# Two transformer blocks on one core: the last GEMM and norm with tokens on partitions, and five smaller moves of order

### What is the reference?

```python
def first_block(x, p, ...):                       # twice:
    hn = _rmsnorm(h, norm_g[i]);  u = hn @ w_in[i]
    a_val, a_glu, a_z, q, k, v, b_z = jnp.split(u, offs, axis=-1)
    ya = _conformer_conv(a_val, a_glu, ...)       # GLU, 31 taps, layernorm, silu
    ya = ya * jax.nn.silu(a_z)
    yb = _window_attention(q, k, v, bias_band, sink[i]) * jax.nn.silu(b_z)
    h = h + jnp.concatenate([ya, yb], axis=-1) @ w_out[i]
    e = _rmsnorm(p[i] @ w_pe[i], pe_g[i])
    h = h + e * jax.nn.sigmoid(h @ w_pg[i])
    ...
    return _rmsnorm(h, final_g)

def second_block(x, ...):                         # layer 0 "fox", layer 1 "swa"
    p = rmsnorm(x, norm_g[i]) @ w_in              # q, k, v, gate (fox: and log_f)
    # fox: s = q k^T * scale + c_query - c_key, c = cumsum(log_sigmoid(f))
    # swa: causal window of 128 with a sink logit per head
    y = attention(...) * jax.nn.silu(gate)
    x = x + y @ w_out
    ...
    return rmsnorm(x, final_g)                    # final_g_2
```

### What was edited?

- **Start.** PE turns the gains first, then groups 0 and 1 of x; groups 2 and 3 go into slots 3 and 5 of the first chunk (before: group 2 ahead of the first GEMM, group 3 in slot 1). ACT's x_hi and DVE's x_lo of layer 0 read x from PSUM (`x_high`, `x_low`); the copies into h come later. `spread_rs` of layer 0 goes from slot 5 to 6.
- **Queries and z[1].** Three evacuations a layer go ahead of the taps of their hook (`ahead` in place of `after`).
- **Norm sums.** Both `ln_sum` go from slot 1 to 2, `ln_spread` from 5 to 6, in both layers.
- **Fox store.** The store to ck_scratch goes from hook 6 to 5, and the reads of it on SP from ahead of piece 3 to ahead of piece 4.
- **Rows of h.** In the swa layer's first chunk (KV), PE turns h back to rows of tokens: 32 transposes, eight in each of slots 3, 7, 11 and 15 (`turn_rows`), each behind the copies of the eight before. ACT copies them out of PSUM at hooks 1, 3, 5 and 7 (`copy_rows`, 2 copies of 128x512 each) into ROW (the space of glu and cm). The space of h takes final_g_2, spread over all partitions by a DMA of 1 MB ahead of a piece of w_out (`gain_rows`).
- **Last GEMM.** swa_w_out goes to N form. The last piece does token block 0's six matmuls first (`halves`), then block 1's.
- **Tail.** DVE adds rows (`row_add`), ACT squares them with a sum along the free axis (`row_square`), POOL takes the root of 128x1 for each block, DVE multiplies by the gain and by the root, and the stores go in pieces of 512 and 1024 columns on SP and 512 on ACT's queue. The transposes, copies, statistics and sums of the old end are gone.

The diff, cut to its core:

```diff
+        ROW = [b[:, :, :].rearrange("p a s -> p (a s)")[:, 0:D] for b in (glu, cm)]
+        row_gain = h[:, :, :].rearrange("p k s -> p (k s)")[:, 0:D]
...
-                chunk(fox_part(2, g), 0, before={3: lambda: fox_bias(0)} if first else None)
+                chunk(fox_part(2, g), 0, before={4: lambda: fox_bias(0)} if first else None)
...
+            def gain_rows():
+                sp.wait_ge(*t.again("w_used", 9))
+                sp.sem_inc(sems["waited"], 1)
+                sp.dma_start(row_gain, row_to_partitions(final_g_2, P)).then_inc(*t.dma("gain_in"))
+
             for order in (EARLY, LATE):
                 for c in range(2):
-                    chunk(so, c, order)
+                    chunk(so, c, order, before={3: gain_rows} if c and order is EARLY else None)
...
             for b in range(NB):
-                sp.wait_ge(*t.see("out_scaled"))
-                sp.sem_inc(sems["waited"], 1)
-                sp.dma_start(out[0, b * P:(b + 1) * P, :], u[:, b * D:(b + 1) * D]).then_inc(*t.dma("out_done"))
+                for at, end in ((0, CH), (CH, 3 * CH)):
+                    sp.wait_ge(*t.see("out_scaled"))
+                    sp.sem_inc(sems["waited"], 1)
+                    sp.dma_start(out[0, b * P:(b + 1) * P, at:end], ROW[b][:, at:end]).then_inc(*t.dma("out_done"))
...
+                if halves:
+                    for b in range(NB):
+                        for n in range(PK):
+                            k = order * PK + n
+                            for m, (w, xx) in enumerate(((w_hi, xh), (w_lo, xh), (w_hi, xl))):
+                                mm = pe.matmul(acc[:, b * CH:(b + 1) * CH], xx[:, k, b * P:(b + 1) * P],
+                                               w[:, slot, n * CH:(n + 1) * CH], start=False, stop=n == PK - 1 and m == 2,
+                                               skip_group_check=True)
+                        mm.then_inc(*t.inc("w_used" if b else "row_half"))
...
+            turn_gains()
             turn_x(0)()
-            turn_gains()
             turn_x(1)()
-            turn_x(2)()
...
-                chunk("T", A, p0, ready=True, work={15: [stats()]} if l else {1: [turn_x(3)], 10: [turn_consts]})
-                chunk("T", A, p1, work={3: [spread_rs()]} if l else {2: [stats()], 5: [spread_rs()]})
+                chunk("T", A, p0, ready=True, work={15: [stats()]} if l else {3: [turn_x(2)], 5: [turn_x(3)], 10: [turn_consts]})
+                chunk("T", A, p1, work={3: [spread_rs()]} if l else {2: [stats()], 6: [spread_rs()]})
...
-                          work={1: {1: [ln_sum(0)]}, 2: {1: [ln_sum(1)], 5: [ln_spread]}}.get(c))
+                          work={1: {2: [ln_sum(0)]}, 2: {2: [ln_sum(1)], 6: [ln_spread]}}.get(c))
...
+            def turn_rows(g):
+                def go():
+                    if g:
+                        pe.wait_ge(*t.see("rows_copied"))
+                    else:
+                        pe.wait_ge(*t.again("s_free"))
+                        pe.wait_ge(*t.again("t_free"))
+                    for b, dst in enumerate((SB, TB)):
+                        for n in range(4):
+                            mm = pe.transpose(dst[:, n * P:(n + 1) * P], h[:, 4 * g + n, b * P:(b + 1) * P], ident[:, :])
+                    mm.then_inc(*t.inc("rows_turned"))
+                return go
...
+            chunk("KV", A, 0, ready=True, work={3 + 4 * g: [turn_rows(g)] for g in range(4)})
+            chunk("T", A, 1, work={2: [rows_there, stats()], 6: [spread_rs()], 10: [turn_keys]})
...
-            chunk("T", B, 1, ready=True, order=EARLY, pieces=6, end=False, work=work)
-            chunk("T", B, 0, order=EARLY, pieces=6, end=False, work={k - 12: s for k, s in work.items()})
-            chunk("T", B, 1, ready=True, order=LATE, pieces=2, begin=False)
-            chunk("T", B, 0, order=LATE, pieces=2, begin=False)
-            for c in range(2, 4):
-                chunk("T", B, (c + 1) % 2)
-
-            pe.wait_ge(*t.again("gemm_free"))
-            for c in range(4):
-                if c == 3:
-                    stats()()
-                pe.wait_ge(*t.see("h_new"))
-                if c >= 2:
-                    pe.wait_ge(*t.see("out_copied"))
-                for b in range(NB):
-                    for n in range(4):
-                        mm = pe.transpose(G[c % 2][:, b * CH + n * P:b * CH + (n + 1) * P],
-                                          h[:, 4 * c + n, b * P:(b + 1) * P], ident[:, :])
-                mm.then_inc(*t.inc("out_turned"))
+            chunk("N", B, 1, ready=True, order=EARLY, pieces=6, end=False, work=work)
+            chunk("N", B, 0, order=EARLY, pieces=6, end=False, work={k - 12: s for k, s in work.items()})
+            chunk("N", B, 1, ready=True, order=LATE, pieces=2, begin=False)
+            chunk("N", B, 0, order=LATE, pieces=2, begin=False)
+            chunk("N", B, 1)
+            chunk("N", B, 0, halves=True)
...
+            def x_low(g):
+                def go():
+                    dve.wait_ge(*t.see("x_turned"))
+                    for n in range(4):
+                        k = 4 * g + n
+                        if n % 2 == 0:
+                            dve.wait_ge(*t.see("x_rounded", 2))
+                        dve.scalar_tensor_tensor(out=XY[0][1][:, k, :], in0=x_bank(g, n), scalar=gains[:, 0, k:k + 1],
+                                                 in1=XY[0][0][:, k, :].bitcast(F32), op0=ALU.mult,
+                                                 op1=ALU.subtract).then_inc(*t.inc("operand_ready" if n == 3 else "dve_step"))
+                return go
...
+            x_low(0)()
             split()
-            dve.wait_ge(*t.again("gains_done"))
-            low(XY[0], 0, gain_of(0))()
+            x_low(1)()
+            split()
+            x_new(0)()
             x_new(1)()
             split()
-            low(XY[0], 1, gain_of(0))()
-            split()
-
-            tail = {0: [x_new(2)], 1: [low(XY[0], 2, gain_of(0))], 2: [x_new(3)], 3: [low(XY[0], 3, gain_of(0))],
+
+            tail = {1: [x_low(2), x_new(2)], 2: [x_low(3), x_new(3)],
...
-                conv_chunk({0: [evac(p0, keys_values())]}, (2, 3, 3, 4, 4, 3, 3, 3), after={7: [q_in(p1)]})
-                conv_chunk(attention(0), (2, 0, 0, 3, 0, 0, 3, 3), after={7: [q_in(p0)]})
+                conv_chunk({0: [evac(p0, keys_values())]}, (2, 3, 3, 4, 4, 3, 3, 3), ahead={7: [q_in(p1)]})
+                conv_chunk(attention(0), (2, 0, 0, 3, 0, 0, 3, 3), ahead={7: [q_in(p0)]})
...
-                conv_chunk({0: [gated, low_att(1), evac(p1, scaled(z[0]))]}, (1, 3, 4, 4, 4, 4, 4, 4), after={7: [evac(p0, scaled(z[1]))]})
+                conv_chunk({0: [gated, low_att(1), evac(p1, scaled(z[0]))]}, (1, 3, 4, 4, 4, 4, 4, 4), ahead={7: [evac(p0, scaled(z[1]))]})
...
+            def row_add(parity, c, blocks=range(NB), pieces=PIECES, event="gemm_done"):
+                def go():
+                    for b in blocks:
+                        if b == blocks[0]:
+                            dve.wait_ge(*t.see(event, pieces))
+                        d = ROW[b][:, c * CH:(c + 1) * CH]
+                        dve.tensor_tensor(d, d, G[parity][:, b * CH:(b + 1) * CH], ALU.add).then_inc(*t.inc("gemm_free" if b else "row_new"))
+                return go
...
+            def part_var():
+                for i in (0, 2):
+                    dve.tensor_tensor(mx[:, 0, :], den[:, 1, :] if i == 0 else mx[:, 0, :], den[:, i, :], ALU.add).then_inc(*t.inc("dve_step"))
+                    dve.wait_ge(*t.own())
+                dve.tensor_scalar(mx[:, 0, :], mx[:, 0, :], 1.0 / D, EPS, ALU.mult, ALU.add).then_inc(*t.inc("dve_step"))
+
+            def row_var(b):
+                squared(1)
+                dve.wait_ge(*t.own())
+                dve.scalar_tensor_tensor(out=rs[:, S + b:S + b + 1], in0=den[:, 3, b:b + 1], scalar=1.0 / D, in1=mx[:, 0, b:b + 1],
+                                         op0=ALU.mult, op1=ALU.add).then_inc(*t.inc("var_ready"))
...
+            chunk({6: [row_add(1, 0, pieces=14)]})
+            chunk({0: [row_add(0, 1, pieces=2)], 2: [squared, gain_there, row_times(0)], 4: [squared, row_times(1)]})
+            chunk({0: [row_add(1, 2)], 2: [squared, row_times(2)], 3: [part_var]})
+            row_add(0, 3, (0,), 1, "row_half")()
+            row_var(0)
+            row_add(0, 3, (1,))()
+            row_times(3, (0,), "row_done")()
+            row_var(1)
+            row_scale(0)
+            row_times(3, (1,), "row_done")()
+            row_scale(1)
...
+            def x_high(g):
+                def go():
+                    act.wait_ge(*t.see("x_turned"))
+                    for n in range(4):
+                        k = 4 * g + n
+                        f_(XY[0][0][:, k, :], x_bank(g, n), ACT.Copy, "x_rounded", scale=gains[:, 0, k:k + 1])
+                return go
...
+            x_high(0)()
             rounded()
-            h_wait()
```

(32 more changed lines are left out.)

73 lines of the change are left out of this document (35 added, 38 removed).

### What did one profiled run look like?

How to read it: one execution, slowest core, us unless ns; L and a number is a source line. 1 busy time by engine, 2 the same in 40 slices (tenths; PEclk the granted TensorE clock), 3 DMA queues, 4 the chain that set the end, 5 groups by cost and what they waited for, 6 DMA issues and landing times.

```text
span 1865.4 us, 36452 instructions
## 1 busy us (share of the span) xinstructions
PE 1835.5 (98%) x14753; PEld 1757.4 (94%) x14753; DVE 1315.6 (71%) x2097; ACT 900.3 (48%) x1308; POOL 43.4 (2%) x48
## 2 busy tenths in 40 slices
PE   8999999999999999999999999999999999999997
PEld 8999999999999999999999799998989999999997
DVE  6898789876679987888776655555565656665754
ACT  5333664545533355455555253544454444465542
POOL 0000000000000000000000110100100000000000
PEclk9999999999999999999999999999999999999999
DMA  7675555555656654555555666566555565545453
GB/s 221 189 208 164 182 148 179 174 177 184 190 176 205 187 181 135 159 175 192 176 181 166 193 180 193 170 191 181 179 161 156 181 192 162 160 141 151 146 171 103
DMA packets 199109, 324.54 MB, mean 174 GB/s; under 512 B 14703, under 2 KB 66111, under 8 KB 198717
## 3 DMA queue, kind: packets, MB, share of 16 engines
q1 hardware_dynamic: 196653, 320.32, 55.6%
q10 hardware_dynamic: 2320, 2.31, 0.5%
...
## 4 chain that ended last, share of the span: by engine, by line
PE 82%; DVE 14%; ACT 2%; DMA 1%; issue 1%; SPq 0%; POOL 0%; ACTq 0%; DVEq 0%; POOLq 0%
PE g L478 68%; DVE w_lo L874 6%; DVE cacc L1109 5%; PE g L487 5%; PE att L563 2%; PE att L606 2%; PE att L586 2%; ACT w_hi L1448 1%; DMA stage<-in_w_in_dram 1%; DMA stage<-in_fox_w_in_dram 0%; PE att L757 0%; DVE mean L1093 0%; ACT a_hi L1457 0%; PE att L544 0%; DVE kk L895 0%
## 5 line engine op out<-in xcount | busy, mean ns | idle before, releaser
L874 DVE TENSOR_TENSOR w_lo<-stage,w_hi 128x1024 fp32r<-128x1024 f32 x577 | 704.9, 1227 | 459.9 <-ACT w_hi L1448 458.9
L1448 ACT CAST w_hi<-stage 128x1024 fp32r<-128x1024 f32 x577 | 598.2, 1046 | 693.4 <-PE g L478 570.5
L478 PE MATMUL g<-a_hi,w_hi 128*128 128x256 f32 x2496 | 717.0, 287 | 0.0
L478 PE MATMUL g<-a_hi,w_lo 128*128 128x256 f32 x2496 | 706.6, 283 | 0.0
L478 PE MATMUL g<-a_lo,w_hi 128*128 128x256 f32 x2496 | 706.3, 283 | 0.0
L478 PEld LDWEIGHTS g<-a_hi,w_hi 128*128 128x128 f32 x2496 | 479.0, 192 | 12.5 <-issue 11.5
L478 PE MATMUL g<-b_hi,w_hi 128*128 128x256 f32 x1696 | 483.2, 285 | 0.0
L478 PEld LDWEIGHTS g<-a_hi,w_lo 128*128 128x128 f32 x2496 | 479.4, 192 | 1.5 <-issue 1.2
L478 PE MATMUL g<-b_hi,w_lo 128*128 128x256 f32 x1696 | 479.9, 283 | 0.0
L478 PE MATMUL g<-b_lo,w_hi 128*128 128x256 f32 x1696 | 479.8, 283 | 0.0
L478 PEld LDWEIGHTS g<-a_lo,w_hi 128*128 128x128 f32 x2496 | 479.1, 192 | 0.0
...
## 6 DMA issues: line engine op xcount, KB each, us to landing
stage<-in_fox_w_in_dram SPq DMA_DIRECT2D x128, 512.0 KB, 3.8
...
stage<-in_w_in_dram SPq DMA_DIRECT2D x128, 256.0 KB, 3.1
...
```

The costliest lines, as they stand in the source:

```text
L478: mm = pe.matmul(acc[:, j * S:(j + 1) * S], w[:, slot, c0 + j * P:c0 + (j + 1) * P], xx[:, k, :], start=st and m == 0 and j % 2 == 0, stop ...
L874: dve.tensor_tensor(w_lo[:, slot, :], stage[:, slot, :], w_hi[:, slot, :].bitcast(F32), ALU.subtract).then_inc(*t.inc("w_split"))
L1448: act.copy(w_hi[:, slot, :], stage[:, slot, :]).then_inc(*t.inc("w_rounded"))
```

### How long did it take before?

| | |
|---|---|
| median of 3 runs | 1866.77 us (1865.61 to 1867.24) |
| the profiled execution, its own time | 1867.17 us |
| span in its trace | 1865.4 us |
| PE busy | 1835.5 us, 98% of the span, 14753 matmuls |
| DVE busy | 1315.6 us, 71% |
| ACT busy | 900.3 us, 48% |
| POOL busy | 43.4 us, 2% |
| DMA | 324.54 MB, mean 174 GB/s |

### Faster or slower?

The kernel now needs 0.76% less time.

The changed kernel took 1852.68 us (median of 4 runs, 1851.75 to 1853.11) where the kernel before took 1866.95 us beside it: a ratio of 0.9924, 95% interval 0.9907 to 0.9941. The forecast was 1851.7, range 1847 to 1857. The profiled execution took 1852.34 us with a span of 1850.6, so 14.8 us of span went; the sum had said 15.1.

What follows compares the result with a forecast made beforehand. PE's stream was taken to bound the kernel, busy 1835.5 of 1865.4 us. The terms summed to -15.1, from 1867.17 to 1852.1, less 0.4 to the median: 1851.7 us, range 1847 to 1857.

Steps and rivals of the forecast that it cites:

- Start and queries of layer 0: First GEMM through layer 0's queries: start's slack plus an evacuation ending 1.25 us earlier; -1.25 us, bounds -1.3 and +1.0.
- Layer 1's queries: Queries of layer 1: only PE's wait for the evacuation goes; -0.8 us, bounds -0.9 and 0.
- z[1] and sums: Norm region, both layers: evacuation wait of 1.4 us goes, 0.75 a layer stays gained; -1.5 us, bounds 0 and -2.8.
- Fox: Fox layer's first scores: PE's 3.40 us wait and the half clock's 1.64 us both go; -5.0 us, bounds -5.3 and -2.5.
- Transposes: Swa layer's KV chunk: 32 transposes enter PE's stream, four groups at 1.11 us; +4.4 us, bounds +3.3 and +5.5.
- Last GEMM: swa_w_out in N form: 32 pieces at 2.730 us instead of 2.888 in T form; -5.05 us.
- Tail: Behind the last GEMM: 9.5 us to the end where it was 15.4; -5.9 us, bounds -7.5 and -4.3.
- the list: Tail's forecast times from H, the end of block 0's six matmuls in the last piece; new end H + 10.9.
- the formula of the Trainium skill for isolated matmuls: Last GEMM, rival: N/2.4 + 2.5 ns a matmul, so N form gives only 1.0 us; time 1855.8; chance 0.10.
- The late piece in fox: Fox layer, rival: weight piece still late behind the moved reads, 2.5 to 5 us come back; chance 0.09.
- the transposes that wait for ACT: KV chunk, rival: transposes and statistics wait for ACT's copies, 5.0 us at four places; 1871.9, slower; chance 0.03.
- the rival on the start: Start, rival: first GEMM 1 us later, none of the -3.55 ahead of fox stays; 1855.3 or 1856.3; chance 0.09.

### Why was the prediction right, step by step?

The forecast of 1851.7 stands 1.0 us from the median, and no term of it is off by more than 1.0. That the sum of the stages comes out at -14.8 where -15.1 was worked out is in part luck: the transposes cost 0.96 less than forecast, and the last GEMM and layer 0's start gave 0.66 and 0.41 less. The rest of the 1.0 is not in the terms: the 0.4 taken off for the median, and a trace that lies 0.3 below the changed kernel's median. The terms, one by one:

- **Start and queries of layer 0, -1.25.** It measured -0.84: -1.06 from the first statistics to the first scores, and +0.22 ahead of them, where the pace of the first matmuls moves more than that from run to run. The queries are worth the 0.96 that undoing them takes back; the 0.45 of slack that was added for the start is not there, and the start takes 0.33 back in stage B. The reason given, that DVE's queue sets the pace there, holds at another point than named: a split at 146.43.
- **Layer 1's queries, -0.8.** Measured -1.00; undone, +0.76.
- **z[1] and sums, -1.5.** Measured -0.50 and -0.85. The step that only a part of the wait can stay was right: the forecast new wait of some 0.7 us at the convolution's half is the row `PE g L489 <- issue`, 0.6 in each layer. What it did not part is which move pays: 0.25 a layer is the evacuation's place and 0.6 the slots'. Layer 0 has 0.33 less than that by the new start.
- **Fox, -5.0.** Measured -4.78, and undone 4.4 without the wait for POOL that is not the moves'. Both prices were right, wait and clock. Named wrongly is what is late next: it said the weight piece, with a cover of 4 us. The weight piece did have that cover: its split ended at 1046.7 and PE came to it at 1051.1, behind the second scores. Next late was DVE's maximum at the second scores, because POOL's addition of the sums held up DVE's split. That cost 0.45 us in the changed kernel and up to 1.6 in others. The same hold was inside the wait of 3.40 before: there the split ahead of the evacuation in kk took 2.03 us beside POOL's addition where 1.22 is usual. The chain of DMA, POOL and DVE behind the reads should have been followed to its consumer as the piece's was.
- **Transposes, +4.4.** Measured +3.44, 0.86 a group. The 1.11 us of the earlier trace rows held the end of the last matmul, which in a stream lies beside the next one; the lower bound of 3.3 was the better value. ACT's copies, 0.59 each, were covered.
- **Last GEMM, -5.05.** Measured -4.39. The pitch is as forecast, 0.2276 us. What is missing is mostly the first three pieces: they are done 0.45 us sooner, and PE then waits for u, the softmax of the last group, 0.43 us idle ahead of attention's first step. The four pieces that hold attention's steps gain 0.11 each instead of 0.16. A gain of rate ahead of a wait for DVE is no gain.
- **Tail, -5.9.** Measured -5.88. The first store left at H + 3.7 where the list had H + 4.0. Block 1's square and root ended 0.5 and 0.6 us ahead of the list (a square with its sum's read took 0.72, not 0.95; a root 0.55, below the 0.7 to 1.6 that was named), and the last scale 0.1 behind it. From the first store's issue to the last landing it was 6.8 us where 6.9 was taken. That bytes in the queues count is shown by the run that leaves a quarter of them out.

The rivals: the formula of the Trainium skill for isolated matmuls ("TensorE: Matmul & The Clock Gate", Back-to-back issue gap) gives, as an estimate, 0.8 us for 24 pieces; they cost 3.05. The late piece in fox and the transposes that wait for ACT did not happen, and the margin of the last was 4.5 us. Of the rival on the start, the first GEMM came 0.8 us sooner and not later, but some of the gain was lost again behind it, 0.33 us.
